# Summing masked score sets on TensorE instead of VectorE in a hybrid decoder layer

## The edit

The sum over the 8 masked sets is taken by 8 accumulating matmuls with the identity, in a part of the bank that held the window scores (`gsum`), and VectorE adds that to the history part in a step of its own (`gadd`). The history masks are four ScalarE instructions for a head, with the mask as scale. ScalarE copies the own keys of all heads once. The queries' scale and the bias table change sign, so that the scores come negated, VectorE takes the minimum and ScalarE's Exp has scale -1; the negation falls away. TensorE waits for `gadd` of a head before it overwrites that head's window banks.

```diff
@@ -168,9 +168,11 @@
         (1, 3): [("expe", 1)], (1, 4): [("expo", 2), ("gkey", 0)], (1, 5): [("expe", 2)],
         (1, 6): [("expo", 3), ("gkey", 1)], (1, 7): [("expe", 3)],
         (2, 0): [("qevac", 1), ("gkey", 2)], (2, 1): [("gscore", 0)], (2, 2): [("gkey", 3), ("gmask", 0)],
-        (2, 3): [("gscore", 1)], (2, 4): [("gmask", 1)], (2, 5): [("gscore", 2)], (2, 6): [("gmask", 2)],
-        (2, 7): [("gscore", 3)],
-        (3, 0): [("qevac", 2), ("gmask", 3)], (3, 1): [("qT", 1)], (3, 2): [("qTe", 1), ("rowsum", 0)],
+        (2, 3): [("gsum", 0), ("gscore", 1)], (2, 4): [("gadd", 0), ("gmask", 1)],
+        (2, 5): [("gsum", 1), ("gscore", 2)], (2, 6): [("gadd", 1), ("gmask", 2)],
+        (2, 7): [("gsum", 2), ("gscore", 3)],
+        (3, 0): [("qevac", 2), ("gadd", 2), ("gmask", 3)], (3, 1): [("qT", 1), ("gsum", 3)],
+        (3, 2): [("qTe", 1), ("gadd", 3), ("rowsum", 0)],
         (3, 3): [("rot_q", 0), ("rowsum_e", 0)], (4, 1): [("qevac", 3)]}
     X_NAT_AT = [(2, 0), (3, 0), (4, 0)]
     tick = 0
@@ -685,6 +686,9 @@
                 elif step == "expe":
                     act.wait_ge(S["hist_exp_done"], i + 1)
                     act.wait_ge(S["rot_step"], 3 * AH)
+                    if i == 0:
+                        act.wait_ge(S["kg_ready"], GH)
+                        A_(KS[:, :, LEVELS, :], kG[:, :, 0:Q], ACT.Copy).then_inc(S["own_keys"], 1)
                     A_(tmp4[:, i, :], bank(HIST_EXP_BANK[i % 2]), ACT.Exp).then_inc(S["eh_ready"], 1)
                     for half in range(2):
                         act.wait_ge(S["win_exp_done"], 2 * i + half + 1)
@@ -698,13 +702,19 @@
                     for half in range(2 * i):
                         act.wait_ge(S["qt_done"], 2 + half)
                         A_(qa[:, 4 * half:4 * half + 4, :].rearrange("p h t -> p (h t)"),
-                           bank(QT_BANK[1 + half], P, 4 * Q), ACT.Copy, scale=SCALE).then_inc(S["qt_ready"], 1)
+                           bank(QT_BANK[1 + half], P, 4 * Q), ACT.Copy, scale=-SCALE).then_inc(S["qt_ready"], 1)
+                elif step == "gmask":
+
+                    act.wait_ge(S["hist_done"], i + 1)
+                    for s in range(TT):
+                        A_(A[:, s, i, :], ps[:, HIST_BANK[i % 2], s * Q:(s + 1) * Q], ACT.Copy,
+                           scale=vecs[:, V_HIST + s:V_HIST + s + 1]).then_inc(S["hist_masked"], 1)
                 elif step == "rowsum_e":
                     act.wait_ge(S["rs_done"], 1)
                     A_(rs[:], bank(RS_BANK, P, 4 * Q), ACT.Copy).then_inc(S["rs_ready"], 1)
                 elif step == "pexp":
-                    act.wait_ge(S["neg_ready"], i + 1)
-                    A_(tmp4[0:Q, i % 4, :], tmp4[0:Q, i % 4, :], ACT.Exp, bias=astat[:, i, 0:1],
+                    act.wait_ge(S["biased"], i + 1)
+                    A_(tmp4[0:Q, i % 4, :], tmp4[0:Q, i % 4, :], ACT.Exp, scale=-1.0, bias=astat[:, i, 0:1],
                        accum_out=astat[:, i, 1:2]).then_inc(S["p_exp"], 1)
                 elif step == "pscale":
                     act.wait_ge(S["p_recip"], i + 1)
@@ -1007,50 +1017,41 @@
                     V.tensor_tensor(KS[:, h, 0:LEVELS, :], EW[:, h, 0:LEVELS, :],
                                     kG[:, h, 0:Q].unsqueeze(1).to_broadcast([P, LEVELS, Q]), ALU.mult)\
                         .then_inc(S["ks_step"], 1)
-                    V.tensor_copy(KS[:, h, LEVELS, :], kG[:, h, 0:Q]).then_inc(S["ks_step"], 1)
                     dve.wait_ge(S["qt_ready"], 1)
                     V.tensor_tensor(QS[:, h], EW[:, h], qw[:, h, :].unsqueeze(1).to_broadcast([P, SETS, Q]), ALU.mult)\
                         .then_inc(S["ks_step"], 1)
-                    dve.wait_ge(S["ks_step"], 4 * h + 3)
+                    dve.wait_ge(S["ks_step"], 3 * h + 2)
+                    dve.wait_ge(S["own_keys"], 1)
                     V.tensor_tensor(kG[:, h, :], kG[:, h, :], tmp4[:, h, :], ALU.mult).then_inc(S["ks_step"], 1)
                 elif step == "gmask":
 
                     h = i
                     if h == 0:
                         dve.wait_ge(S["mask_in"], 32)
-                    dve.wait_ge(S["hist_done"], h + 1)
-                    scores = bank(HIST_BANK[h % 2], P, TT * Q).rearrange("p (s t) -> p s t", s=TT)
-                    history = vecs[:, V_HIST:V_HIST + TT].unsqueeze(2).to_broadcast([P, TT, Q])
-                    V.tensor_tensor(A[:, :, h, :], scores, history, ALU.mult).then_inc(S["hist_masked"], 1)
                     for half in range(2):
                         dve.wait_ge(S["win_done"], 2 * h + half + 1)
                         if half == 0 and h:
-                            dve.wait_ge(S["win_step"], 2 * h - 1)
+                            dve.wait_ge(S["win_summed"], h)
                         V.tensor_tensor(mk[:, 4 * half:4 * half + 4, :],
                                         bank(WIN_BANKS[h % 2][half], Q, 4 * Q).rearrange("p (s t) -> p s t", s=4),
                                         wmask[:, 4 * half:4 * half + 4, :], ALU.mult).then_inc(S["win_masked"], 1)
-                    dve.wait_ge(S["win_masked"], 2 * h + 2)
-                    if h:
-                        dve.wait_ge(S["win_step"], 2 * h)
-                    V.tensor_reduce(out=wsum[:], in_=mk[:].rearrange("p s t -> p t s"), op=ALU.add, axis=AX_X)\
+                elif step == "gadd":
+
+                    dve.wait_ge(S["hist_masked"], TT * (i + 1))
+                    dve.wait_ge(S["win_summed"], i + 1)
+                    V.tensor_tensor(A[0:Q, 0, i, :], A[0:Q, 0, i, :], ps[0:Q, WIN_BANKS[i % 2][0], 4 * Q:5 * Q], ALU.add)\
                         .then_inc(S["win_step"], 1)
-                    dve.wait_ge(S["win_step"], 2 * h + 1)
-                    dve.wait_ge(S["hist_masked"], h + 1)
-                    V.tensor_tensor(A[0:Q, 0, h, :], A[0:Q, 0, h, :], wsum[:], ALU.add).then_inc(S["win_step"], 1)
                 elif step == "bias":
 
                     pm = tmp4[0:Q, i % 4, :]
                     dve.wait_ge(S["s_done"], i + 1)
                     if i == 0:
-                        dve.wait_ge(S["ks_step"], 4 * GH)
+                        dve.wait_ge(S["ks_step"], 3 * GH)
                     if i >= 4:
                         dve.wait_ge(S["tr_done"], i - 3)
-                    V.tensor_tensor_reduce(out=pm, in0=bank(S_BANK[i % 2], Q), in1=bias[:], scale=1.0, scalar=-3e38,
-                                           op0=ALU.add, op1=ALU.max, accum_out=astat[:, i, 0:1])\
+                    V.tensor_tensor_reduce(out=pm, in0=bank(S_BANK[i % 2], Q), in1=bias[:], scale=1.0, scalar=3e38,
+                                           op0=ALU.add, op1=ALU.min, accum_out=astat[:, i, 0:1])\
                                                .then_inc(S["biased"], 1)
-                    dve.wait_ge(S["biased"], i + 1)
-                    V.tensor_scalar(astat[:, i, 0:1], astat[:, i, 0:1], -1.0, None, ALU.mult)\
-                        .then_inc(S["neg_ready"], 1)
                 elif step == "precip":
                     dve.wait_ge(S["p_exp"], i + 1)
                     V.reciprocal(astat[:, i, 2:3], astat[:, i, 1:2]).then_inc(S["p_recip"], 1)
@@ -1340,7 +1341,7 @@
                         pe.wait_ge(S["eye_in"], 32)
                         pe.wait_ge(S["la_ready"], 1)
                     else:
-                        pe.wait_ge(S["hist_masked"], GH)
+                        pe.wait_ge(S["hist_masked"], TT * GH)
                     pe.wait_ge(S["q_ready"], 1 if i == 0 else 3)
                     for half in range(1 + i):
                         for f in range(4):
@@ -1350,24 +1351,31 @@
                                                        of[:, h * P:(h + 1) * P], ident[0:Q, 0:Q])
                         last.then_inc(S["qt_done"], 1)
                 elif step == "gscore":
-                    pe.wait_ge(S["ks_step"], 4 * i + 4)
+                    pe.wait_ge(S["ks_step"], 3 * i + 3)
+                    pe.wait_ge(S["own_keys"], 1)
                     pe.wait_ge(S["eh_ready"], GH)
                     pe.wait_ge(S["ew_ready"], 2 * GH)
-                    pe.wait_ge(*((S["qt_ready"], 1) if i < 2 else (S["hist_masked"], i - 1)))
+                    pe.wait_ge(*((S["qt_ready"], 1) if i < 2 else (S["hist_masked"], TT * (i - 1))))
                     for s in range(TT):
                         last = mm(ps[:, HIST_BANK[i % 2], s * Q:(s + 1) * Q], kG[:, i, s * P:(s + 1) * P],
                                   QS[:, i, LEVELS, :], True, True)
                     last.then_inc(S["hist_done"], 1)
                     for half in range(2):
                         if i >= 2:
-                            pe.wait_ge(S["win_masked"], 2 * (i - 2) + half + 1)
+                            pe.wait_ge(S["win_step"], i - 1)
                         for f in range(4):
                             s = 4 * half + f
                             q = QS[:, i, s, :] if s < LEVELS else qw[:, i, :]
```

(17 more changed lines are left out.)

## The program it belongs to

```python
def gla_chunked(q, k, v, log_a):                       # 4 gated heads, dk=128, dv=256
    b = cumsum(log_a)
    scores = einsum('td,sd,tsd->ts', q, k, exp(b_t - b_s))   # for s <= t only
    o = scores @ v
def dilated_attention(q, k, v):                        # 8 heads, hd=128, rotary
    # three banded branches (window, dilation); merged by their softmax denominators
def token_mixer(u, ...):
    proj = u @ w_in
    return concatenate([gla(...) , dilated_attention(...)]) @ w_out
# then LN, gated MLP with a causal conv of width 3, LN
```

## The kernel as it stood

| | before |
|---|---|
| median of 3 runs | 963.51 us (962.65 to 963.64) |
| profiled execution, span of the slowest core | 962.0 us |
| DMA, whole span | 317.09 MB, mean 330 GB/s |
| PE / DVE / ACT busy | 852.4 / 846.7 / 582.3 us |
| chain that ended last | DMA 42%, DVE 37%, PE 12%, ACT 5% |
| gscore, gmask of the four heads | about 278 to 304 us |
| copy of the own keys (DVE), 128x66 | 4 times, mean 186 ns |
| negation of a head's maximum (DVE), 66x1 | 8 times, mean 149 ns (five of them in the stretch looked at) |
| splitting half a block | DVE 1216 ns, ACT 1053 ns |

### One profiled run, no edit

The page is one execution under the profiler, slowest core; times in us unless marked ns, Lnnn a source line. Parts: engine busy times, 40 slices in busy tenths (PEclk is TensorE's granted clock), DMA queues, the critical chain, the costliest instruction groups (busy, mean ns, idle before and its releaser), DMA issues.

```text
span 962.0 us, 10775 instructions; the slowest of 8 cores (957.1 to 962.0 us)
## 1 busy us (share of the span) xinstructions
PE 852.4 (89%) x3838; PEld 564.8 (59%) x3838; DVE 846.7 (88%) x1086; ACT 582.3 (61%) x843; POOL 11.4 (1%) x7
## 2 busy tenths in 40 slices
PE   4858889998998799979999799989987999989987
PEld 1546667785565477868875455555544555545543
DVE  5799898999799899988889799888889988878898
ACT  2311212644544555647677599787776877978784
POOL 0000000000000000000000000000004000000000
PEclk9977778789998989999999899999989999989998
DMA  8999999999999999999999999999999999999993
GB/s 271 340 336 333 341 335 337 340 341 338 342 341 328 312 334 322 330 341 340 331 330 348 342 330 342 337 344 331 343 336 340 334 344 339 343 336 337 346 322 129
DMA packets 46781, 317.09 MB, mean 330 GB/s; under 512 B 5285, under 2 KB 5607, under 8 KB 10244
## 3 DMA queue, kind: packets, MB, share of 16 engines
q1 hardware_dynamic: 45506, 311.32, 95.4%
q10 hardware_dynamic: 1223, 5.11, 1.7%
HBM read 315.62 MB, written 0.52 MB: 329 GB/s over the span
## 4 chain that ended last, share of the span: by engine, by line
DMA 42%; DVE 37%; PE 12%; ACT 5%; issue 3%; SPq 0%; ACTq 0%; DVEq 0%
DMA ring<-w_stream 37%; DVE wL L883 14%; PE ps L1190 12%; DVE ring L891 10%; DMA ring<-w_ada_t 6%; DVE wLmore L883 4%; ACT wH L609 3%; DVE tmp L933 1%; DVE uL L938 1%; ACT u2f L826 1%; DVE wsum L1035 0%; DVE zL L1069 0%; DVE yc L1167 0%; DVE yc L1173 0%; DVE kA L988 0%
## 5 line engine op out<-in xcount | busy, mean ns | idle before, releaser
L883 DVE TENSOR_TENSOR wL<-ring,wH 128x1024 fp32r<-128x1024 f32 (+1 forms) x230 | 268.6, 1210 | 52.3 <-ACT wH L609 51.7
L609 ACT ACTIVATE wH<-ring 128x1024 fp32r<-128x1024 f32 (+1 forms) x230 | 231.2, 1045 | 117.0 <-DMA ring<-w_stream 101.6
L891 DVE CUSTOM_DVE_ANT_0 ring<-ring,csil 128x2048 f32<-128x2048 f32 x96 | 218.0, 2284 | 15.7 <-ACT csil L600 9.2
L1190 PE MATMUL ps<-uH,wH 128*128 128x512 f32 x208 | 94.7, 455 | 36.9 <-DVE uL L938 22.6
L883 DVE TENSOR_TENSOR wLmore<-ring,wHmore 128x1024 fp32r<-128x1024 f32 x68 | 85.2, 1298 | 10.9 <-ACT wHmore L609 10.9
L1190 PE MATMUL ps<-uH,wL 128*128 128x512 f32 x208 | 92.9, 447 | 0.0
L1190 PE MATMUL ps<-uL,wH 128*128 128x512 f32 x208 | 92.7, 446 | 0.0
L883 DVE TENSOR_TENSOR wLmore<-more,wHmore 128x1024 fp32r<-128x1024 f32 x64 | 75.0, 1216 | 7.6 <-ACT wHmore L609 7.5
L1190 PE MATMUL ps<-wHmore,u2H 128*66 128x512 f32 x176 | 73.3, 416 | 5.4 <-DVE wLmore L883 5.4
L609 ACT ACTIVATE wHmore<-ring 128x1024 fp32r<-128x1024 f32 x68 | 68.8, 1059 | 15.2 <-DMA ring<-w_stream 13.7
L1190 PEld LDWEIGHTS ps<-uH,wH 128*128 128x128 f32 x208 | 45.1, 217 | 55.7 <-issue 30.9
(11 more groups left out here) (230 smaller groups left out, 1493.9 us busy)
## 6 DMA issues: line engine op xcount, KB each, us to landing
ring<-w_stream SPq DMA_DIRECT2D x137, 1024.0 KB, 15.1
ring<-w_ada_t SPq DMA_DIRECT2D x96, 1024.0 KB, 11.9
more<-w_stream SPq DMA_DIRECT2D x48, 1024.0 KB, 21.1
ring<-w_first SPq DMA_DIRECT2D x8, 912.0 KB, 11.8
xk<-x_t SPq DMA_DIRECT2D x16, 256.0 KB, 12.1
xn<-x_nat ACTq DMA_DIRECT2D x4, 1024.0 KB, 11.5
ring<-w_stream SPq DMA_DIRECT2D x8, 512.0 KB, 20.1
out<-outf SPq DMA_DIRECT2D x2, 256.0 KB, 2.0
```

The lines of the kernel that those rows point to most:

```text
L609: A_(split_half(i)[0][:, 0:size], raw, ACT.Copy).then_inc(S["w_hi"], 1)
L883: V.tensor_tensor(lo[:, 0:size], raw, hi[:, 0:size].bitcast(F32), ALU.subtract)\
L891: V.tensor_tensor_reduce(out=slot[:], in0=slot[:], in1=csil[:], scale=1.0, scalar=0.0, op0=ALU.mult, op1=ALU.add, accum_out=mod[:, i:i + 1])\
L1190: return nc.tensor.matmul(out_, lhsT, rhs, start=first, stop=last, skip_group_check=True)
```

## On the chip

The edit hardly moved the run time (+0.38%).

| | before | after |
|---|---|---|
| median, same chip | 963.58 us (962.65 to 964.32, 4 runs) | 967.19 us (966.40 to 968.79, 4 runs) |
| ratio | | 1.0038 (95% interval 1.0026 to 1.0050) |
| profiled execution, slowest core | 962.0 us | 967.0 us |
| DMA, mean over the span | 330 GB/s | 328 GB/s |
| PE / DVE / ACT busy | 852.4 / 846.7 / 582.3 us | 850.5 / 839.8 / 586.0 us |

On the two other chips used further down, some runs had one die at a clearly lower granted clock and took over 1% longer; ratios and core spans leave them out, the medians of times do not.

A forecast was written before the change was run, and what follows sets the result against it. The weight stream sets the end, except where VectorE or TensorE frees ring slots too late. 963.5 less 0.6 plus a few tenths for TensorE's delay gave 963.2 us, range 960.5 to 966.3 us.

The forecast's parts named there:

- VectorE would lose 6.1 us of reductions and masks: Between 287 and 304 us VectorE loses four reductions of 1.11 us and four history masks of 0.42 us, 6.1 us.
- the first sum would make TensorE stand still for some 4.5 us: Ahead of the second head's scores, TensorE waits some 4.5 us for masks that before were ready only at 288.7 us.
- four sums are 4.6 us of work: On TensorE, each sum of eight products takes 1.1 us, and all four take 4.6 us.
- TensorE would be 4 to 5 us late behind the gated heads: TensorE reaches the next projection halves some 4 to 5 us late, after getting back waits of 3.2 and 1.1 us.
- the delay to be swallowed before the value stage: TensorE's delay of some 4 to 5 us is made up before the value stage, by slack and queued transfers.
- TensorE's 5.65 us of slack from 310 to 345 us: From 310 to 345 us TensorE is busy for only 29.35 of 35 us, leaving 5.65 us to absorb its delay.
- the lighter VectorE gives 0.6 us: From 345 to 400 us, dropping the last four heads' negations from a nearly full VectorE gains about 0.6 us.
- the 0.96 on which the prediction rested: From 345 to 400 us the DMA engines are busy for 0.96 of the time, 2.2 us of idle DMA.
- later stages run at 0.97 to 1.00: After 400 us DMA is busy at 0.97 to 1.00, so a lighter VectorE could win little more there.
- The way to the other side: Late ring slots leave the DMA queue dry, half of the 4.5 us is not made up, kernel ends at 966 us.
- Slower: The whole kernel becomes slower by over 0.2%: chance 0.23, against 0.52 for within 0.2% and 0.25 for faster.

## Review

### Why the prediction was wrong

The main cause of the outcome (967.19 us instead of 963.58 us): TensorE waits 4.90 us for the first head's masks, since the first sum stands ahead of the second head's scores. With the lower granted clock behind that wait (2.6 us) and the added sums (4.5 us of busy time) it comes 6.3 us later than before to the transposes of the attention queries, 308.66 instead of 302.33 us on the medians of the cores. The split of weight blocks waits for its buffers, the ring's slots come free late, the DMA share from 300 to 320 us falls from 0.91 to 0.715 (medians of the cores), and 3.9 us of a stream that is near full elsewhere are lost. With all the work kept and each sum moved one step later in the order, behind the next head's scores, the cores took 0.85 us less than the kernel before (0.4 to 1.4; medians over cores at a granted clock of 0.92 or more), where the change, run again on another chip, took 3.7 us more (3.0 to 4.4).

Point by point:

- That VectorE would lose 6.1 us of reductions and masks and some copies and negations, held in the main: with copies and negations the forecast was 8.0 us, and its busy time fell by 6.9 us.
- That the first sum would make TensorE stand still for some 4.5 us held: 4.90 us in the trace. That four sums are 4.6 us of work held as well: 4.5 us at full clock (1.12 us each).
- That TensorE would be 4 to 5 us late behind the gated heads was too little: from the first head's scores to the transposes of the attention queries it took 30.4 us instead of 23.8 us, 6.6 us more. The part left out was the clock, which the prediction put at nothing without a reason. Behind the idle time TensorE was granted 0.50, and the first sum and the second head's scores took 5.35 us, where the next sum and scores took 2.78 us at full clock: 2.6 us more.
- **The step that failed is "So I expect the delay to be swallowed before the value stage".** It set TensorE's 5.65 us of slack from 310 to 345 us, and transfers queued several blocks deep, against a delay of 4 to 5 us. But the slack that counted was the ring's lead, the blocks already loaded or on their way, and that ran out first: DMA share was already 0.67 from 300 to 310 us, ahead of that slack, and TensorE was busy for 20.00 of 20 us up to 320 us. Nor was the delay swallowed later: the transposes of the second and third attention head's softmax weights came at 332.17 and 342.41 us instead of 327.28 and 337.36 us, still 4.9 and 5.1 us late. Transfer time that passed with idle DMA can't be made up where the DMA share is near 1.00 anyway. A much smaller delay is nearly swallowed: with one product in place of eight for each sum (seven of the eight masked sets left out) and the wait kept, TensorE came to the transposes of the queries 1.6 us later than in the kernel before, and the cores took only 0.35 and 0.5 us more on two chips. With the products kept and the wait taken away (three heads' sums left out) it came 2.8 us earlier than in the kernel before, and the cores took 1.25 us less. The wait and the products together carried the delay past the lead; neither did so alone.
- That the lighter VectorE gives 0.6 us, from the stage of 345 to 400 us, was of the right order, but in the wrong place. With the sum alone put back on VectorE, the cores took 1.3 us less than before (0.6 to 2.0), and the DMA's pause from 300 to 320 us was gone (share 0.98 to 1.00 on all cores, median 0.91 before). From 345 to 400 us there was little room: the 0.96 on which the prediction rested is the lowest of the eight cores, their median is 0.985, so 0.8 us of idle DMA and not 2.2 us. (That later stages run at 0.97 to 1.00 is misread as well: from 800 to 962 us the share is 0.90.) In the changed kernel VectorE was as full as before from 345 to 400 us (54.12 of 55 us).
- The way to the other side was named with its mechanism, late slots and a dry queue, and 966 us; it happened, at 967.19 us. "Slower" had a chance of 0.23, and should have been the likeliest case, since the delay of TensorE was reckoned at 4 to 5 us and the kernel before, with no such delay, already had 1.8 us of idle DMA (0.09 of 20 us) in that very stretch.

### What to carry to other kernels

Moving work from a full engine to one that looks free costs time where the receiving engine has to wait for the giver: put the moved step where its input is ready by the giver's own lag (read both engines' times of the same step from the trace), not where the order of the algorithm has it. Moving the sums by one step was worth some 4.5 us here (from 3.7 us above the kernel before to 0.85 us below, on two chips). And where a transfer stream sets the end, hold the sum of all delays against the stream's lead at that point, not against the slack of a computing engine later on. Here 2.9 us of products and 7.2 us of wait and low clock cost 0.05 and 1.65 us alone, against the kernel with the sum on VectorE, and 5.0 us together.

### What the runs showed of the hardware

The clock's share was larger than I had thought: one idle time of 4.90 us took another 2.6 us by the granted 0.50 behind it. The kernel before has such a drop too, behind its wait of 3.19 us at the transposes: 0.66 from 300 to 310 us, and the eight transposes took 1.14 us instead of 0.66 us.

A third level was seen beside 1.2 and 2.4 GHz. In some runs a pair of cores was granted 0.81 for tens of microseconds: cores 2 and 3 in the kernel before (every stretch of 10 us from 240 to 320 us), cores 4 and 5 in the kernel with the later sums (230 to 310 us). The other pair of the same die was at 1.00 from 250 to 300 us in both. Cores 2 and 0 of the kernel before, from 285 to 300 us (busy time of PE, PEld, DVE, ACT and POOL with the times executed, then granted clock, DMA share, GB/s):

```profile
285.00:300.00 15.00, 15.00 (x100) 11.33 (x98) 14.79 (x24) 6.27 (x7) 0.00 (x0) 0.81 0.98 331
285.00:300.00 15.00, 13.49 (x100) 9.35 (x98) 14.79 (x24) 7.74 (x9) 0.00 (x0) 1.00 0.99 342
```

In the kernel with the later sums the spans of the pair were 6.7 us above the median of the other six cores, with a DMA share of 0.69 and 0.66 from 300 to 320 us. In the kernel before the same level did no such harm: 960.4 and 959.4 us, among spans of 957.1 to 962.0 us, with shares of 0.91 and 0.86. There VectorE was the full engine, whatever the clock of TensorE (14.76 to 14.79 of 15 us on all eight cores from 285 to 300 us). The Trainium skill, page "TensorE: Matmul & The Clock Gate", Part 1, tells of a peak-current limiter that sets a whole die to 13/16 of the clock. The level agrees (13/16 is 0.8125); that the whole die is set does not agree, since here it was two cores of four, and the measurement decides.
